# Moving the scaling of sliding attention's probabilities from VectorE to GpSimd, and two slots forward

### Which function is being tuned?

```python
def swa_sink_mixer(q, k, v, sinks):
    ...
    sc = jnp.einsum('bcqhgd,bckhd->bchgqk', qb, kb).astype(jnp.float32) * (HEAD_DIM ** -0.5)
    ...
    sc = jnp.where(mask[None, :, None, None], sc, NEG_INF)
    ...
    probs = jax.nn.softmax(jnp.concatenate([sc, sink], axis=-1), axis=-1)[..., :-1]
    o = jnp.einsum('bchgqk,bckhd->bcqhgd', probs.astype(vb.dtype), vb)
```

### Which lines change?

`swa_norm` becomes work of GpSimd: an add, a power with exponent -1 (in place of VectorE's reciprocal) and the multiply by the broadcast result, with the same wait for `swa_exp` and the same signal `swa_pn`. Its distance from `swa_cur` falls from 4 slots to 2, for chunk 1 to 1; in each chunk it now stands behind `swa_prev` and ahead of the next chunk's `swa_cur`, and so ahead of the next `dv` in GpSimd's list. A column of -1 is set once at the start, and the waits for these settings count one more. The places of the other steps and the lists of TensorE and ScalarE are as before.

```diff
-        for step, name in zip((0, 1, 4, 5, 7), ("swa_cur", "swa_prev", "swa_norm", "swa_PT", "swa_o")):
+        for step, name in zip((0, 1, (2, 1, 2, 2)[c], 5, 7), ("swa_cur", "swa_prev", "swa_norm", "swa_PT", "swa_o")):
             put(u + step, name, c)
...
+    neg_one = small(6)
...
+            pool.memset(neg_one, -1.0).then_inc(pool_init, 1)
+            pool.wait_ge(pool_init, 3)
...
+                elif kind == "swa_norm":
+                    c = e[1]
+                    o = c % 2
+                    pool.wait_ge(swa_exp, layer * TILES + c + 1)
+                    step(pool.tensor_tensor(rl[o], psum_k[o], esink[o], ALU.add))
+                    step(pool.tensor_tensor(rl[o], rl[o], neg_one, ALU.pow))
+                    pool.tensor_tensor(prob[o][:], prob[o][:], rl[o][:, :, None].to_broadcast([P, C_HEADS, P]),
+                                       ALU.mult).then_inc(swa_pn, 1)
...
-                elif kind == "swa_norm":
-                    c = e[1]
-                    o = c % 2
-                    dve.wait_ge(swa_exp, layer * TILES + c + 1)
-                    step(dve.tensor_tensor(rl[o], psum_k[o], esink[o], ALU.add))
-                    step(dve.reciprocal(rl[o], rl[o]))
-                    done(dve.tensor_tensor(prob[o][:], prob[o][:], rl[o][:, :, None].to_broadcast([P, 6, P]),
-                                           ALU.mult), swa_pn)
```

More of the change, by code:

```diff
@@ L1750, in _ @@
             pool.memset(neg_big, NEG).then_inc(pool_init, 1)
-            pool.wait_ge(pool_init, 2)
+            pool.memset(neg_one, -1.0).then_inc(pool_init, 1)
+            pool.wait_ge(pool_init, 3)
             def pre(layer, stage, m):
@@ L1935, in _ @@
             dve.memset(still[:], 0.0).then_inc(still_zero, 1)
-            dve.wait_ge(pool_init, 2)
+            dve.wait_ge(pool_init, 3)
             spent = {}
```

### Where does the old version spend its time?

How to read it: one execution, slowest core, us unless ns; L and a number is a source line. 1 busy time by engine, 2 the same in 40 slices (tenths; PEclk the granted TensorE clock), 3 DMA queues, 4 the chain that set the end, 5 groups by cost and what they waited for, 6 DMA issues and landing times.

```text
span 1248.9 us, 20397 instructions
## 1 busy us (share of the span) xinstructions
PE 1224.7 (98%) x7873; PEld 1114.4 (89%) x7873; DVE 841.4 (67%) x1365; ACT 616.0 (49%) x1204; POOL 138.1 (11%) x208
## 2 busy tenths in 40 slices
PE   9998999999999999999999899999999999999998
PEld 8887898999999998888898788889999999888887
DVE  5565463988888852358975745459888888433688
ACT  6444333655555642237664443345555555322474
POOL 2002450100000000003030035310000000000120
PEclk9998999999999999999999999999999999999999
DMA  7322242224333353320232222322333333444001
GB/s 245 105 64 56 68 135 68 68 70 116 104 102 102 104 169 136 149 85 17 85 108 79 72 81 68 102 67 69 102 102 102 105 113 105 169 152 168 18 17 68
DMA packets 124464, 122.31 MB, mean 98 GB/s; under 512 B 5200, under 2 KB 108752, under 8 KB 124368
## 3 DMA queue, kind: packets, MB, share of 16 engines
q1 hardware_dynamic: 123680, 120.48, 30.9%
q10 hardware_dynamic: 688, 0.53, 0.1%
HBM read 118.90 MB, written 2.10 MB: 97 GB/s over the span
## 4 chain that ended last, share of the span: by engine, by line
PE 92%; DVE 5%; ACT 2%; issue 1%; POOL 0%; DVEq 0%; ACTq 0%
PE bank L993 29%; PE bank L995 28%; PE bank L994 28%; PE bank L1203 2%; DVE w_lo L1882 1%; PE bank L1322 1%; ACT prob L1671 1%; PE bank L1262 1%; PE bank L1270 1%; DVE prob L2259 1%; PE bank L1306 1%; ACT w_hi L1400 1%; PE bank L1283 0%; DVE rope_a L1909 0%; DVE rope_b L1910 0%
## 5 line engine op out<-in xcount | busy, mean ns | idle before, releaser
L993 PE MATMUL bank<-w_hi,h_hi 128*128 128x384 f32 (+2 forms) x564 | 201.9, 358 | 0.9 <-DVE w_lo L1882 0.9
L994 PE MATMUL bank<-w_lo,h_hi 128*128 128x384 f32 (+2 forms) x564 | 195.9, 347 | 0.0
L1880 DVE TENSOR_TENSOR w_lo<-raw,w_hi 128x1024 fp32r<-128x1024 f32 x70 | 83.6, 1233 | 133.7 <-ACT w_hi L1400 133.5
L993 PE MATMUL bank<-h_hi,w_hi 128*128 128x256 f32 x568 | 161.0, 283 | 0.1
L995 PE MATMUL bank<-h_hi,w_lo 128*128 128x256 f32 x568 | 160.7, 283 | 0.0
L994 PE MATMUL bank<-h_lo,w_hi 128*128 128x256 f32 x568 | 160.7, 283 | 0.0
L995 PE MATMUL bank<-w_hi,h_lo 128*128 128x384 f32 (+2 forms) x468 | 158.4, 339 | 0.0
L1400 ACT ACTIVATE w_hi<-raw 128x1024 fp32r<-128x1024 f32 x70 | 70.6, 1053 | 160.6 <-PE bank L995 160.6
L995 PE MATMUL bank<-w_hi,mid_lo 128*128 128x512 f32 x352 | 137.0, 389 | 0.0
L993 PE MATMUL bank<-T_hi,w_hi 128*128 128x256 f32 x448 | 126.8, 283 | 0.0
L994 PE MATMUL bank<-T_lo,w_hi 128*128 128x256 f32 x448 | 126.8, 283 | 0.0
(11 more groups left out here) (294 smaller groups left out, 2915.5 us busy)
## 6 DMA issues: line engine op xcount, KB each, us to landing
raw<-in_w_ffn_in SPq DMA_DIRECT2D x88, 512.0 KB, 3.8
raw<-in_w_ffn_out SPq DMA_DIRECT2D x44, 512.0 KB, 4.1
raw<-in_w_in SPq DMA_DIRECT2D x40, 384.0 KB, 3.8
raw<-in_w_out SPq DMA_DIRECT2D x16, 512.0 KB, 3.9
gw<-in_w_gate SPq DMA_DIRECT2D x16, 512.0 KB, 3.4
raw<-in_w_in SPq DMA_DIRECT2D x10, 512.0 KB, 4.2
raw<-in_w_ple SPq DMA_DIRECT2D x4, 512.0 KB, 6.0
x<-in_x_in SPq DMA_DIRECT2D x3, 512.0 KB, 6.8
```

Of the source, the lines that this page charges most:

```text
L993: pe.matmul(out_ap, a_hi, b_hi, start=start, stop=False, skip_group_check=True)
L994: pe.matmul(out_ap, a_hi, b_lo, start=False, stop=False, skip_group_check=True)
L1880: last = dve.tensor_tensor(lo, raw[q % RAWS][:, cols], hi, ALU.subtract)
```

### How long did it take before?

| | us |
|---|---|
| median of 3 timed runs (1251.97 to 1252.6) | 1252.48 |
| profiled execution, its own time | 1250.65 |
| its span, first to last instruction | 1248.9 |
| TensorE busy | 1224.7 |
| VectorE busy | 841.4 |
| ScalarE busy | 616.0 |
| GpSimd busy | 138.1 |

### What was expected?

TensorE was busy 1224.7 of 1248.9 us, so only idle time and slow clock could be won. Layer 0's 5.98 and layer 1's 3.71 made 9.7 us, less 3.4 for clock: 6.3 off 1252.48, so 1246.2; range 1237 to 1251.5.

### Did it help?

The edit saved 0.87% of the run time.

The changed kernel takes 1241.44 us (median of 4 executions, 1241.35 to 1241.7); the kernel before, run beside it, 1252.54. The ratio is 0.9913 [0.9895, 0.993]. The forecast was 1246.2, so the direction was right, the time lay within the range, and the gain was 11.1 us where 6.3 had been worked out. Between the two profiled executions it is 1250.65 - 1241.7 = 8.95 us, and the spans (1248.9 and 1240.0) say the same.

A forecast was written before the change was run, and what follows sets the result against it.

The forecast's parts named there:

- Chunk 0: Transposes of chunk 0: GpSimd done by about 56.0, TensorE's wait gone, +3.04 us in layer 0 and +3.06 in layer 1.
- The multiply: GpSimd's new 128x768 broadcast multiply takes 1.47 us, bounds 1.47 to 1.86, plus 0.3 waiting its turn beside the split.
- Chunk 1: Transposes of chunk 1: TensorE waits about 1.8 us for the scaling where 1.26 was, -0.55 us in each layer.
- VectorE: VectorE per chunk: 1.3 us back, 1.47 charged for the multiply and 0.3 for dv, net +0.47 us of work.
- Chunk 2: Previous-chunk scores of chunk 2 start 24.0 us behind chunk 1's transposes: +0.8 us in layer 0, +0.05 in layer 1.
- this sign of being right: Waits at the transposes of chunks 1 and 2 left at 1.5 to 2.1 us, now for GpSimd.
- Chunk 3: Transposes of chunk 3: GpSimd done by 112.2, before the old scaling began, wait gone, +1.15 us in each layer.
- The clock: One 1.2 GHz stretch of 1.7 us a layer behind the new waits, 3.4 us taken off; bounds none to two.
- The rival that the clock takes the rest of the gain: Two or three slow stretches of 1.7 us in each layer: 1249.6 to 1253 us; chance 0.12.
- The base: Sum made on the profiled execution (1250.65 us, span 1248.9) but taken from the timed median of 1252.48.
- That GpSimd and VectorE hardly disturb each other: Multiply slips between VectorE's work, VectorE keeps its 1.3 us: 1233.7 us, or 1237.1 with slow stretches; chance 0.20.
- Rival 3, the long multiply: GpSimd's multiply takes 3.5 us: 1255 us; 6 us lost per us above 1.47, slower from 3.1; chance 0.08.

The follow-up runs named there:

- both kernels on the multiply: Changed kernel with GpSimd's multiply left out (probabilities unscaled): 1232.81 us; changed kernel with a second GpSimd pass over the probabilities, adding zeros: 1248.74 us.
- the split moved: One weight split (strip three after bq) moved one slot later, behind chunk 2's transposes and masks: 1235.67 us on the changed kernel, 1228.55 on VectorE's early scaling.
- VectorE's kernel: Kernel before with one line changed: VectorE keeps the scaling, at the new early slots (2, 1, 2, 2): 1237.94 us, repeated 1238.03.
- the kernel with the late place: Changed kernel with the old slot distances (4 behind the scores), GpSimd doing the scaling: 1255.99 us, ratio 1.0053.

### Why was the prediction right, and where it was short?

*Chunk 0: right.* Forecast: the scaling done by 56.0, the wait gone, +3.04 and +3.06. The multiply ended at 55.79, no wait, +3.20 and +3.22.

*The multiply: right.* 1.47 us worked out from two rows on one line, 1.47 us measured alone, 1.72 to 1.76 in turns with the split (bounds 1.47 to 1.86; 0.3 us of turns had been put beside it). The estimate of 1.69 us, from the figure in the Trainium skill, GPSIMD Engine Reference, § 3.1 Elementwise — side-by-side cycle accounting, is too high for this form.

*Chunk 1: right.* 1.66 us of wait for GpSimd where 1.8 had been worked out, since VectorE lost less than charged (next point).

*VectorE: right in kind, too dear.* Charged were 1.47 us for the multiply and 0.3 for `dv`, 1.77 a chunk. The split lost 3.62 - 2.21 = 1.41, and 0.2 of it goes to `dv` (2.41 - 2.21, by the kernel without the multiply). In chunk 2 the rotation's last two instructions, from 89.04 to the next start at 91.19, took 2.15 us where they took 0.73 before, and lost 1.42. This is the first mis-sized term: 0.36 us a chunk, which enters chunk 1 and chunk 2.

*Chunk 2: right, with one part missed.* The repeated run of the change shows it without a slow stretch (TensorE in time order):

```profile
72.86 0.88 PE L1271 MATMUL bank<-tab,prob 128*128 128x128 f32 x6 [1.66 <-POOL prob L1828]
...
89.44 0.88 PE L1271 MATMUL bank<-tab,prob 128*128 128x128 f32 x6 [0.57 <-POOL prob L1828]
...
96.38 0.94 PE L1263 MATMUL bank<-cT 64*128 64x128 f32 x12 [2.90 <-ACT prob L1664]
```

The scores start 96.38 - 72.86 = 23.52 us behind chunk 1's transposes; 24.0 had been worked out as 13.45 to the last exponential, 8.68 to the mask and 1.84 to the scores. Measured in that run: 13.30 (86.16), 8.33 (94.49) and 1.89. The mask was cheaper by 0.35, the VectorE term again. The wait at the transposes is 0.57 us, not 1.7 (none in the profiled execution), so this sign of being right did not come: 0.83 of the difference was paid earlier, at the own scores of chunk 2 (74.56 in this run, 74.84 above), where TensorE waited for `y_lo`. The prediction followed the blocked split to the mask, but VectorE has the output of chunk 0 to split in between, and TensorE reaches those scores sooner than before. The end of the chain is the same, so this cost the sum nothing.

*Chunk 3: right.* The lines before:

```profile
115.37 0.88 PE L1270 MATMUL bank<-tab,prob 128*128 128x128 f32 x6 [1.15 <-DVE prob L2259]
...
733.04 0.87 PE L1270 MATMUL bank<-tab,prob 128*128 128x128 f32 x6 [1.14 <-DVE prob L2259]
```

+1.15 had been put; with full clock the distance from chunk 2's scores fell from 12.93 (733.04 - 720.11) to 11.63 in layer 1, +1.30. In layer 0 a slow stretch took this back (13.13). The split was said to start about 1 us behind the exponentials here too, but it started 2.3 us behind them (110.82 and 108.52). After the change that of layer 0 began at 107.22, when the multiply was over (106.62); that of layer 1 began inside the multiply, at 720.92, and took 3.46 us in place of 2.74. No wait of TensorE came of it.

*The clock: right in size.* 3.4 us had been taken off. Against the distances of 23.52 and 11.63 at full clock, the profiled execution lost 24.20 - 23.52 = 0.68 and 24.35 - 23.52 = 0.83 between chunk 1 and the scores of chunk 2, and 13.13 - 11.63 = 1.50 behind them: 3.0 us in all. The rival that the clock takes the rest of the gain falls.

*The sum.* At full clock the terms are 3.20 + 3.22 for chunk 0, +1.19 and -0.34 from chunk 0 to chunk 1 (forecast 0.99 and -0.55), 24.80 - 23.52 = 1.28 and 24.07 - 23.52 = 0.55 for chunk 2 (forecast 0.8 and 0.05), 1.28 and 1.30 for chunk 3: 11.7, where the prediction had 9.7. With 3.0 us of clock that leaves 8.7 of the 8.95 measured. About half of the 2.0 us that were missing lie in chunk 2, where the charge on VectorE enters; the rest is 0.1 to 0.2 us at each of the other steps. (The range has a slip at its upper end: 1249.6 and 2.3 make 1251.9, where 1251.5 was put. Nothing hangs on it.)

*The base.* The step that fell short was taking the profile's sum from the median. The profiled execution of before was 1.89 us faster than the median run beside the change (1250.65 and 1252.54), and that difference I put to slow clock. There are no clocks for the timed runs beside the change, so this is not shown for them; over the 22 runs of the kernel before beside the experiments, mean granted clock and time go together: 1248.0 to 1248.4 us at 0.997, 1248.7 to 1250.2 at 0.996, 1250.3 to 1250.5 at 0.994 and 1251.5 to 1252.7 at 0.993 and 0.992. A median with more slow stretches behind the old waits has more to gain than the profile shows. After the change it is flat: 1241.7 at 0.994, 1241.35 to 1241.45 at 0.997. So the miss of 4.8 us is 1.9 from the base, 2.0 from order, 0.4 from clock, and 0.5 in remainders (0.26 of it the profiled execution of after above its median). On other runs of before, with a median of 1250.41, the gain was 9.25.

*The rivals.* That GpSimd and VectorE hardly disturb each other falls with the split's 3.62 us and with both kernels on the multiply. The rule of the Trainium skill, SBUF — State Buffer, § Who interferes with whom, holds here: instructions with two SBUF inputs on VectorE lost nearly the multiply's whole length (1.41 and 1.42 us). Those that read PSUM kept theirs beside other work of GpSimd: L1919 its 0.55 at 87.99 beside the power, and `y_lo` its 0.56 (0.55 at 74.15) beside a product of two SBUF tiles:

```profile
118.20 0.83 POOL L1801 TENSOR_TENSOR bv<-bv,decay 128x384 f32<-128x384 f32 x1
```

```profile
118.34 0.56 DVE L1940 TENSOR_TENSOR y_lo<-bank,y_hi 128x384 fp32r<-128x384 f32 x1 [0.84 <-ACT y_hi L1372]
```

Beside the multiply itself none ran for its whole length, so there it is not shown.

Rival 3, the long multiply, was off: 1.76 us at most, deciding only from 3.1. The two kernels on the multiply show that its price was nearly right.

### What carries over to other kernels?

Before a step goes to another engine, try it earlier on the engine that it is on: here that one line gave the whole gain and 3 us more (7 with the split moved), since VectorE had a gap there. A large two-input operation on GpSimd is not free for VectorE: where VectorE has two SBUF inputs beside it, charge VectorE the operation's length, and look through GpSimd's list for entries ahead that wait for something else. When a wait goes, follow the list to what is late next (here a weight split ahead of a mask, 9.5 us once it was moved on VectorE's kernel), and, where repeated runs differ in granted clock, base the forecast on a run of the same clock as the profile.

### What was not expected of the hardware?

The slow clock costs less than the work that it delays where a wait follows. By equal work against the repeated run, TensorE of the profiled execution lost 1.40 us from the transposes of chunk 1 to being ready for those of chunk 2 in layer 0 (17.41 and 16.01), 2.59 in layer 1 (706.80 - 688.19 = 18.61, and 16.02), and the 1.50 behind the scores of chunk 2: 5.5 us, of which 3.0 shows in the time. In layer 1 the wait of 0.56 us at the transposes vanished and that of 2.89 at the scores shrank to 1.77, so the scores came only 0.83 later. The repeated run has its stretches at 1.2 GHz behind those scores instead, in both layers, and the same span to 0.3 us.

A power on six columns (1.37 us at 52.63) is nearly as long on GpSimd as the multiply on 768 (1.47), and an add on the same six columns takes 0.20 (111.20 in the kernel with the late place). VectorE's reciprocal, which it replaces, took 0.19.
